# x in column halves around the first weight chunk, q turned inside the second projection, an output chunk split after the softmax

## The diff under test

Three edits. At the start, SyncE loads columns 0 to 511 of x, then the first weight chunk, then columns 512 to 1023; the seven small loads into `col_rows` are issued by ScalarE's queue instead; TensorE turns the second half of x inside the first group, between its two chunks. In the second projection, q is turned ahead of the last group into banks 0 to 3, k after it into the same banks, and the last group's rows are copied out after k's. The split of chunk `N_WO + 2` is done after the softmax by ScalarE and VectorE.

```diff
@@ SyncE
-            for t in range(NT):
-                sp.dma_start(h[:, t, :], a["x"][0, t * P:(t + 1) * P, :]).then_inc(x_in[t], 16)
-            for r, name in enumerate(("e_norm1", "e_norm2", "o_norm1", "o_norm2")):
-                sp.dma_start(col_rows[48 + 8 * r:56 + 8 * r, :], ...
-            sp.dma_start(col_rows[0:48, :], ...
-            for r, name in enumerate(("e_fox_q_norm", "e_fox_k_norm")):
-                sp.dma_start(col_rows[80 + r:81 + r, :], a[name]).then_inc(S["col_in"], 16)
+            def load_x(half):
+                cs = slice(half * BLK, (half + 1) * BLK)
+                for t in range(NT):
+                    sp.dma_start(h[:, t, cs], a["x"][0, t * P:(t + 1) * P, cs]).then_inc(x_in[2 * half + t], 16)
+            load_x(0)
             for n in range(N_IN, N_FFN):
                 load(n, dense_source(n), n)
+                if n == 0:
+                    load_x(1)
@@ TensorE, col_group
                 for half in range(2):
+                    if fresh is not None and half == 1:
+                        turn_rows(h, 4, 1, [(x_in[2 + t], 16) for t in range(NT)])
                     if fresh is None or half == 1:
                         pe.wait_ge(S["lo_done"], n0 + half + 1)
@@ TensorE, start
             pe.transpose(bank[0][:, 0:82], col_rows[:, :], ident[0:82, 0:82]).then_inc(S["col_T"], 1)
-            turn_rows(h, 4, 1)
@@ TensorE, second projection
+            def turn_heads(w, src):
+                pe.wait_ge(S["qk_rows_done"], w + 2)
+                for hp in range(4):
+                    if w == 1:
+                        pe.wait_ge(S["qk_T"], 4 + hp + 1)
+                    for hh in (2 * hp, 2 * hp + 1):
+                        for t in range(NT):
+                            at = (hh % 2) * TOK + t * P
+                            m = pe.transpose(bank[hp][:, at:at + P], src[:, t, hh * P:(hh + 1) * P], ident)
+                    m.then_inc(S["qk_tr"], 1)
             for g in range(6):
+                if g == 5:
+                    turn_heads(0, zq1)
                 row_group(N_QKV + 2 * g, ...
-            for w, src in enumerate((zq1, zk1)):
-                pe.wait_ge(S["qk_rows_done"], w + 2)
-                if w == 1:
-                    pe.wait_ge(S["z_out"], 10)
-                for hp in range(4):
...
+            turn_heads(1, zk1)
             pe.wait_ge(S["qk_T"], 12)
             attention(H1, qT1, kT1, zv1, H0,
-                      {6: ...
+                      {0: lambda: pe.wait_ge(S["z_out"], 10),
+                       6: ...
@@ ScalarE
+            for r, name in enumerate(("e_norm1", "e_norm2", "o_norm1", "o_norm2")):
+                act_e.dma_start(col_rows[48 + 8 * r:56 + 8 * r, :], ...
+            act_e.dma_start(col_rows[0:48, :], ...
+            for r, name in enumerate(("e_fox_q_norm", "e_fox_k_norm")):
+                act_e.dma_start(col_rows[80 + r:81 + r, :], a[name]).then_inc(S["col_in"], 16)
             act_e.wait_ge(S["consts_done"], 1)
...
             for n in range(N_QKV + SPL, N_WO + SPL):
+                if n == N_WO + SPL - 1:
+                    turned_heads(0, qT1)
+                    continue
                 split(n)
                 c = n - SPL - N_QKV
-                if c % 2 == 1:
+                if c % 2 == 1 and c < 11:
+                    rows_of_group(c // 2)
...
-            for w, dst in enumerate((qT1, kT1)):
-                for hp in range(4):
...
+            turned_heads(1, kT1)
+            rows_of_group(5)
             softmax(H1, H0, rows_out1, {6: lambda: turned(4, 6, 0)})
+            split(N_WO + SPL - 1)
             split(N_WO + SPL)
@@ VectorE
             for c in range(N_WO - N_QKV):
-                if c < 9:
+                if c < 8:
                     split(N_QKV + SPL + c)
                 rotary_step(c)
-                if c >= 9:
+                if 8 <= c < 11:
                     split(N_QKV + SPL + c)
             softmax(H1, H0, lambda i: cst(C_BIAS, 384), {7: lambda: turned(4, 6, 0)})
+            split(N_WO + SPL - 1)
             split(N_WO + SPL)
```

More of the change, by code:

```diff
@@ L282, in build @@
         S = {n: ctx.enter_context(nc.semaphore(n)) for n in names}
-        x_in = [ctx.enter_context(nc.semaphore(f"x_in{t}")) for t in range(NT)]
+        x_in = [ctx.enter_context(nc.semaphore(f"x_in{t}")) for t in range(2 * NT)]
         raw_in = [ctx.enter_context(nc.semaphore(f"raw_in{i}")) for i in range(RAW)]
@@ L904, in _ @@
                           {(0, 2): lambda: turn_rows(h, 0, 1, h_waits(2, 1))} if g == 0 else None)
-            for w, src in enumerate((zq1, zk1)):
-                pe.wait_ge(S["qk_rows_done"], w + 2)
-                if w == 1:
-                    pe.wait_ge(S["z_out"], 10)
-                for hp in range(4):
[L910 to L914, removed]
+            turn_heads(1, zk1)
             pe.wait_ge(S["qk_T"], 12)
             attention(H1, qT1, kT1, zv1, H0,
-                      {6: lambda: turn_rows(rows_out1, 6, 0, [(S["o_done"], H0 + 4)] * NT),
+                      {0: lambda: pe.wait_ge(S["z_out"], 10),
+                       6: lambda: turn_rows(rows_out1, 6, 0, [(S["o_done"], H0 + 4)] * NT),
                        7: lambda: (x_ready(4, 3), row_part(N_WO, 0, 6, (0, 1), used=False)),
@@ L1091, in squares @@
                     if r == 0:
-                        act_e.wait_ge(x_in[t], 16)
+                        act_e.wait_ge(x_in[2 * half + t], 16)
                     else:
@@ L1140, in softmax @@
                 weighted(heads - 1)
+            for r, name in enumerate(("e_norm1", "e_norm2", "o_norm1", "o_norm2")):
+                act_e.dma_start(col_rows[48 + 8 * r:56 + 8 * r, :], a[name].rearrange("o (k p) -> (o k) p", p=P))\
+                    .then_inc(S["col_in"], 16)
+            act_e.dma_start(col_rows[0:48, :], a["e_gdn_conv"][0].rearrange("k (c p) -> (k c) p", p=P))\
+                .then_inc(S["col_in"], 16)
+            for r, name in enumerate(("e_fox_q_norm", "e_fox_k_norm")):
+                act_e.dma_start(col_rows[80 + r:81 + r, :], a[name]).then_inc(S["col_in"], 16)
             act_e.wait_ge(S["consts_done"], 1)
@@ L1277, in _, with rows_of_group, turned_heads @@
             squares(2, 1)
+            def rows_of_group(g):
+                act_e.wait_ge(S["chunk_used"], N_QKV + 2 * g + 2)
+                if g == 0:
+                    act_e.wait_ge(S["root_done"], 3)
+                for b in range(2):
+                    m = act_e.activation((zq1, zk1, zv1)[g // 2][:, b, (g % 2) * BLK:(g % 2 + 1) * BLK],
+                                         bank[4 + 2 * (g % 2) + b][:, :], ACT.Copy, scale=rstd[:, 4 + b:5 + b])
+                m.then_inc(S["z_out"], 1)
+            def turned_heads(w, dst):
+                for hp in range(4):
+                    act_e.wait_ge(S["qk_tr"], 4 + 4 * w + hp + 1)
+                    act_e.activation(dst[:, 2 * hp:2 * hp + 2, :],
+                                     bank[hp][:, :].rearrange("p (c t) -> p c t", c=2), ACT.Copy)\
+                        .then_inc(S["qk_T"], 1)
             for n in range(N_QKV + SPL, N_WO + SPL):
+                if n == N_WO + SPL - 1:
+                    turned_heads(0, qT1)
+                    continue
                 split(n)
                 c = n - SPL - N_QKV
-                if c % 2 == 1:
[L1282 to L1289, removed]
+                if c % 2 == 1 and c < 11:
+                    rows_of_group(c // 2)
                 if c in (3, 7):
```

## What the kernel has to compute

```python
def reference(x, ...):
    h = x                                             # (1, 256, 1024) float32
    # layer 0
    h = h + even_mixer(rms_norm(h, e_norm1), e_w_in, ...)   # first step: z = h @ w_in
    h = h + swiglu(rms_norm(h, e_norm2), ...)
    # layer 1
    h = h + odd_mixer(rms_norm(h, o_norm1), o_w_qkv, o_q_norm, o_k_norm, o_w_out, pos)
    h = h + moe_swiglu(rms_norm(h, o_norm2), ...)     # 8 experts, top 2
    return h

def odd_mixer(h, w_qkv, q_norm, k_norm, w_out, pos):
    fq, fk, fv = jnp.split(h @ w_qkv, 3, axis=-1)
    q = rope(rms_norm(to_heads(fq, 8), q_norm), pos)
    k = rope(rms_norm(to_heads(fk, 8), k_norm), pos)
    v = to_heads(fv, 8)
    return from_heads(moba_attention(q, k, v)) @ w_out    # causal softmax(q k^T) v, 8 heads
```

## Baseline

| | before |
|---|---|
| time, median of 3 runs | 1506.93 us (1506.75 to 1507.65) |
| profiled execution: its own time | 1507.05 us |
| its span in the trace | 1505.2 us |
| TensorE busy (PE) | 1454.1 us, 97% |
| VectorE busy (DVE) | 1189.5 us, 79% |
| ScalarE busy (ACT) | 977.7 us, 65% |
| chain that ended last | PE 91%, DVE 5%, ACT 2%, issue 1% |

### Its profile

How to read it: one execution, slowest core, us unless ns; L and a number is a source line. 1 busy time by engine, 2 the same in 40 slices (tenths; PEclk the granted TensorE clock), 3 DMA queues, 4 the chain that set the end, 5 groups by cost and what they waited for, 6 DMA issues and landing times.

```text
span 1505.2 us, 20115 instructions
## 1 busy us (share of the span) xinstructions
PE 1454.1 (97%) x7495; PEld 1237.2 (82%) x7495; DVE 1189.5 (79%) x991; ACT 977.7 (65%) x839; POOL 65.6 (4%) x43
## 2 busy tenths in 40 slices
PE   7997999999998879999999999999999999999998
PEld 7886879999887768888888888888888888888886
DVE  4857666555668378898888888888888888888997
ACT  4744244544556457777777777777777777777774
POOL 1020000000022020000000000000000000000300
PEclk9998999999999989999999999999999999999999
DMA  9570135555554169999999999999999999999994
GB/s 340 176 265 1 57 112 185 178 175 202 181 183 152 43 205 385 393 366 385 393 374 368 396 382 362 395 384 363 397 390 359 389 392 371 374 395 368 382 393 188
DMA packets 198820, 444.15 MB, mean 295 GB/s; under 512 B 7234, under 2 KB 29988, under 8 KB 198644
## 3 DMA queue, kind: packets, MB, share of 16 engines
q1 hardware_dynamic: 196004, 433.79, 79.3%
q0 software_dynamic: 2768, 9.72, 1.8%
HBM read 431.43 MB, written 12.06 MB: 295 GB/s over the span
## 4 chain that ended last, share of the span: by engine, by line
PE 91%; DVE 5%; ACT 2%; issue 1%; DMA 0%; SPq 0%; POOL 0%; DVEq 0%; ACTq 0%
PE bank L529 28%; PE bank L531 28%; PE bank L530 28%; PE bank L768 2%; PE bank L1009 2%; DVE w_lo L1407 2%; PE bank L515 1%; DMA raw<-in_e_w_in_dram 0%; PE bank L960 0%; ACT w_hi L1083 0%; PE bank L952 0%; DVE h L1978 0%; DVE att_s L1485 0%; ACT arena L1299 0%; ACT x_hi L1107 0%
## 5 line engine op out<-in xcount | busy, mean ns | idle before, releaser
L1407 DVE TENSOR_TENSOR w_lo<-raw,w_hi 128x2048 fp32r<-128x2048 f32 x402 | 920.2, 2298 | 210.2 <-ACT w_hi L1083 209.7
L1083 ACT ACTIVATE w_hi<-raw 128x2048 fp32r<-128x2048 f32 x402 | 770.6, 1918 | 306.9 <-PE bank L531 304.2
L529 PE MATMUL bank<-w_hi,x_hi 128*128 128x512 f32 x1120 | 444.4, 397 | 9.0 <-DVE arena L1996 4.4
L531 PE MATMUL bank<-w_lo,x_hi 128*128 128x512 f32 x1120 | 437.5, 391 | 0.0
L530 PE MATMUL bank<-w_hi,x_lo 128*128 128x512 f32 x1120 | 436.7, 390 | 0.0
L529 PEld LDWEIGHTS bank<-w_hi,x_hi 128*128 128x128 f32 x1120 | 210.9, 188 | 52.2 <-DVE w_lo L1407 4.8
L531 PEld LDWEIGHTS bank<-w_lo,x_hi 128*128 128x128 f32 x1120 | 210.7, 188 | 45.0
L530 PEld LDWEIGHTS bank<-w_hi,x_lo 128*128 128x128 f32 x1120 | 211.1, 189 | 41.4
L529 PE MATMUL bank<-w_hi,a_hi 128*128 128x512 f32 x536 | 209.0, 390 | 0.3 <-DVE w_lo L1407 0.2
L530 PE MATMUL bank<-w_hi,a_lo 128*128 128x512 f32 x536 | 208.6, 389 | 0.0
L531 PE MATMUL bank<-w_lo,a_hi 128*128 128x512 f32 x536 | 208.6, 389 | 0.0
(11 more groups left out here) (326 smaller groups left out, 902.1 us busy)
## 6 DMA issues: line engine op xcount, KB each, us to landing
raw<-in_o_exp_w_gate_up_dram SPq DMA_DIRECT2D x224, 1024.0 KB, 8.6
raw<-in_o_exp_w_down_dram SPq DMA_DIRECT2D x112, 1024.0 KB, 8.3
raw<-in_e_ffn_w_gate_up_dram SPq DMA_DIRECT2D x22, 1024.0 KB, 5.0
raw<-in_e_w_in_dram SPq DMA_DIRECT2D x14, 1024.0 KB, 12.5
raw<-in_o_w_qkv_dram SPq DMA_DIRECT2D x12, 1024.0 KB, 5.1
raw<-in_e_ffn_w_down_dram SPq DMA_DIRECT2D x11, 1024.0 KB, 4.9
x_rows_dram<-gain POOLq DMA_DIRECT2D x2, 2304.0 KB, 12.2
raw<-in_e_w_out_dram SPq DMA_DIRECT2D x4, 1024.0 KB, 5.0
```

The source lines that it names most:

```text
L529: pe.matmul(dst, lhs[0], rhs[0], start=first, stop=False, skip_group_check=True)
L531: return pe.matmul(dst, lhs[0], rhs[1], start=False, stop=final, skip_group_check=True)
L1083: act_e.activation(w_hi[:, k % SPL, :], raw[:, k % RAW, :], ACT.Copy).then_inc(S["hi_done"], 1)
L1407: dve.tensor_tensor(w_lo[:, k % SPL, :], raw[:, k % RAW, :], w_hi[:, k % SPL, :].bitcast(f32), ALU.subtract).then_inc(S["lo_done"], 1)
```

## Timing with the edit

Change in run time: +0.38%.

| | before | after |
|---|---|---|
| time, median (range), runs | 1507.34 us (1506.75 to 1507.89), 6 | 1513.22 us (1510.16 to 1515.48), 6 |
| ratio, 95% interval | | 1.0038 [1.0026, 1.0049] |
| profiled execution: its own time | 1507.05 us | 1514.23 us |
| its span in the trace | 1505.2 us | 1512.4 us |
| TensorE busy | 1454.1 us | 1455.1 us |

The kernel became slower by 5.9 us (0.39%), outside the range of the forecast. TensorE has the same work (1 us more of busy time); most of what is lost is waiting, and some is work at half pace.

What follows compares the result with a forecast made beforehand. TensorE was taken to bound the kernel before and after, so what counts is when it gets its operands. 1506.9 + 4.8 (start) - 2.7 (second projection) = 1509.0 us, range 1506.3 to 1511.5.

Steps and rivals of the forecast that it cites:

- within 0.2%: Whole kernel: time stays within 0.2% of before, chance 0.61, against 0.05 faster and 0.34 slower.
- +4.8 us at the start: First projection: second chunk begins 3.8 us late, plus 1 us for the clock; the loss stays.
- -2.7 us in the second projection: Second projection's end: k's turns skip a 1.56 us wait, fewer copies precede the scores, which start near 475.6.
- The gap, forecast at some 6 us: Between the first two chunks: TensorE idles some 6 us for turns, x_hi copies, w_hi copy and w_lo subtraction.
- the first chunk would land 2.8 us earlier: Kernel start: chunk issued about 2.5 us earlier; 2.8 us taken for its landing and the first matmul.
- The clock, taken at 1 us as half a chance of 2: Matmuls behind the gap: half a chance of 2 us more from half pace after idling, entered as +1.
- Nothing later in this projection waits, so it stays: Rest of the first projection: no later wait absorbs the start's delay, so +4.8 us remains.
- The moved split of the third output chunk, no cost: Behind the softmax: the split finds ScalarE free and its chunk is wanted later, so no cost.
- The way to the other side that the prediction names: Start and attention: chunk lands 4 us earlier, clock holds through the gap, attention gains over 3.5 us, giving 1505.6 us.

## Review

### Why the prediction was wrong

The prediction was 1509.0 us, range 1506.3 to 1511.5, with "within 0.2%" as the likeliest outcome: +4.8 us at the start, -2.7 us in the second projection. Measured were 1513.22 us against 1507.34 us before. The gap it foresaw came, and the sign is right, but terms of the start were mis-sized, and two losses further on had no term.

**Main cause of the measured outcome.** Turning the second half of x between the first two weight chunks puts TensorE's turns, ScalarE's four `x_hi` copies and the whole split of the second chunk in a row. TensorE stands idle for 5.57 us, and the clock granted to it falls meanwhile, so the next 3.3 us go at half pace. With the start edit alone the kernel took 1517.05 us, with the second-projection edits alone 1505.06 us, before 1507.54 us. With only the turns moved back ahead of the first group, and the changed load order kept, it took 1504.26 us; with only the copies moved behind the split of the second chunk, 1510.64 us. So it is the place of the turns, made dear by the order of work on ScalarE and VectorE, and not the order of the loads.

**The gap, forecast at some 6 us:** right, 5.57 us. The chain of turns (1.03), copies, `w_hi` (1.93) and `w_lo` (2.29) came as the durations said.

**The step that failed: the first chunk would land 2.8 us earlier.** It was issued 2.4 us earlier (2.13 against 4.51) and its first copy came 0.8 us earlier (10.40 against 11.22). The prediction took the earlier issue, and a little more, for an earlier landing. GpSimd's two loads of narrow weight columns, 48 KB in rows of 16 and 32 bytes, were in flight in both kernels; before, they met the end of x and the first part of the chunk, after, more of the chunk. With them held back until the chunk had landed, it took 6.4 us from issue to landing, not 8.2. By the Trainium skill, "DMA: Bandwidth & Descriptors", section "Specifications", a transfer needs at least 512 bytes for the full rate. The trace agrees in that all DMA engines together moved 112 GB/s while the small pieces were in flight, and 328 GB/s over the same time without them. In the sum this term was 2.0 us too favourable. The 0.8 us is itself that of one pair of traces. With the old start and the second-projection edits the first copy began at 10.56, and with the new load order it began between 10.02 and 10.40 in four traces, so the gain lies between 0.2 and 1.2 us, and in no pair near 2.8. What a landing 2.8 us earlier would have been worth in time is not shown. With the narrow loads held, a first matmul 1.25 us earlier ended the first chunk 0.36 us earlier, but half pace at the start lasted 1.2 to 6.1 us from trace to trace, also where the first matmul stood at nearly the same place.

**The clock, taken at 1 us as half a chance of 2.** It fell. Behind the gap 15 matmuls took 3.34 us at a granted clock of 0.50 (1.2 GHz), and the second chunk took 7.3 us, not 5.8: +1.5. Without the gap there was no such dip, in the kernel before and in three kernels whose wait there was 1.32 us or less; in all four kernels with a gap of 5.6 us it was there. The Trainium skill, "TensorE: Matmul & The Clock Gate", section "Part 1: The HAM clock gate", says that an idle TensorE returns to half rate. By that rule the dip behind a gap of 5.6 us was to be expected, and these traces agree.

**"Nothing later in this projection waits, so it stays":** no wait came, but the delay still grew, from 7.2 us at the end of the first group to 8.8 us at the first score. The kernel before has a second dip there, with TensorE busy (6.8 us from 79.4); in the kernel after it lasted 10.2 us, which costs some 1.7 us more. It is not shown to come from the change: with the start edit alone it lasted 6.8 us, and the delay was 8.6 us at both points; in the eight traces it lasted between 3.4 and 10.2 us.

The start adds up: -0.8 (first matmul), -0.1 (first chunk), +1.0 (turns), +5.6 (gap), +1.5 (half pace) give +7.2 us at the end of the first group, 34.4 against 27.2, and with the longer second dip +8.8 us at the first score.

**The second projection, -2.7 us:** right, 2.6 to 3.0 us in each of four kernels that have the edits. It works as the prediction said: k's turns no longer wait 1.56 us for the last eviction (the copy of the last group's rows out of their banks), and q's copies and that eviction no longer stand between the projection and the scores.

**The moved split of the third output chunk, no cost:** right. ScalarE does it at 507.59, behind the last score, and TensorE is 5.9 us behind the kernel before at the last score (495.9 against 490.0) and still 5.9 us at the router's first matmul (532.17 against 526.26).

**Behind the attention no change was forecast; the profiled pair shows +1.3 us.** Late in the expert stage TensorE waits once, at 1441.95, because the `w_hi` copy of a chunk waited 2.83 us for its load. Five of the eight traces have a wait there, of the start edit alone and the second-projection edits alone too; that of the kernel before has none. Why that load lands late in some executions stays open.

**What the profiled pair leaves for the medians.** Its 7.2 us against the 2.1 forecast is 5.1 us more: 1.9 from the first chunk, 0.5 from the clock behind the gap, 1.6 from the second dip and 1.3 from the late load, less 0.2 in the second projection. The medians differ by 5.9 us. Single executions of one kernel lie up to some 9 us apart (1500.39 to 1509.55 with the turns back), so they are read here for where the loss lies and the medians for its size.

The way to the other side that the prediction names adds up, by its own figures, to some 1506.0 us and not 1505.6. None of its three conditions came: the first chunk landed 0.8 us earlier, the clock fell, and attention gained 2.9 us.

### What to carry to other kernels

When a load is split so that work can start on its first half, look at every in-order engine for what now stands behind the second half: here the split of the next weights, 1.93 and 2.29 us on two engines, waited behind copies that it needs nothing from. Put what is ready first in program order, and follow the side chain too (here squares, mean, root), or it becomes the next wait. Price an earlier issue by what is in flight at that time, not by the difference of the issue times.

### What the runs showed of the hardware

- Two loads of 48 KB in all, in rows of 16 and 32 bytes, held a 1 MB load of another queue back by 1.4 to 1.8 us: it took 6.4 us to landing without them in one trace, and 7.8 to 8.2 us with them in five.
- Half pace at the start of the matmuls lasted very differently: 1.2 us from 12.60 with the turns back, 3.8 us from 12.97 in the kernel after, 6.1 us from 12.80 with the start edit alone. A difference of 1 or 2 us between two traces at the start is no gain of an edit by itself.
- TensorE's clock also fell while it was busy all the time: 49 matmuls in 10.20 us at 0.50 in the stretch from 85.0, and in the kernel before 33 in 6.80 us:

```profile
79.40:86.20 6.80, 6.80 (x33) 6.80 (x33) 6.53 (x8) 2.41 (x4) 3.86 (x2) 0.50 0.57 178
```
